# A chunk inverse in packed 32x32 blocks, with VectorE's block transposes and a corner product

## The chip, the cores and the metric
The kernel runs on one core of a Trainium2 chip: TensorE (matmuls and weight loads), VectorE, ScalarE, GpSimd, and SyncE, which issues most DMAs. The metric is the device time of one execution in microseconds (us). Lower is better.

## The reference
The program is two transformer blocks on 512 tokens of width 1024. The change touches one stage of the second block, the RWKV-7 mixer, and in it the delta-rule recurrence. Per head (16 heads, N = 64) and token, with a state of 64 x 64:

```python
sa = jnp.einsum('bhvk,bhk->bhv', state, -kk_t)
state = (state * w_t[:, :, None, :] + sa[..., None] * (kk_t * a_t)[:, :, None, :]
         + v_t[..., None] * k_t[:, :, None, :])
return state, jnp.einsum('bhvk,bhk->bhv', state, r_t)
```

It runs over the tokens forward and backward (d = 0 and d = 1 below). The kernel doesn't step through tokens. It cuts the 512 tokens into NCH = 8 chunks of CH = 64. Inside a chunk the values of `sa` depend on one another through a strictly triangular 64 x 64 matrix L, so that the chunk needs an inverse of I + L; then eight serial steps carry the state from chunk to chunk. All of it is float32.

## The kernel before
Work is laid out by lane: `pe_*`, `act_*`, `dve_*` and `pool_*` write the instruction streams of TensorE, ScalarE, VectorE and GpSimd. A lane is in order; between lanes there are semaphores (`wait_ge`, `then_inc`). Two heads share the 128 partitions, so the scan has eight blocks b of two heads.

For each block there are five kinds of work, each a generator that yields between its parts: head (h: decays and rates), rows (r: operands turned to token rows), middle (m: chunk products, masks, the inverse, and one product `g1`), advance (a: the eight serial steps of three parts) and tail (t: normalisation and gate). `stages` runs them as a software pipeline: in step b it runs the advance of block b, the middle and rows of b + 1, the head of b + 2 and the tail of b - 1. In what order their parts stand in a lane's stream is written out by hand, in the strings of `ORDER`: one letter is one part. Steps go from b = -2 to 6; `pe_last` and its like finish the last block beside the output projection.

The inverse is in `pe_middle`, `act_middle`, `dve_middle` and `pool_middle`. A block has 16 matrices (8 chunks, 2 directions) of two heads each, 64 x 64. It works by levels: from the inverse of diagonal blocks of size n it makes that of blocks of size 2n. GpSimd writes I + L (`R.LM`) and its 2 x 2 diagonal part (`R.XT`), VectorE turns that (`R.X`). Then a level has two products: Y = mask * (LM x X), where TensorE writes a PSUM bank and VectorE masks it into `R.Y`, and X' = XT x Y, copied by ScalarE into `R.X`; for XT, TensorE turns X against the identity (`pe_turned_pairs`, line 2940) and ScalarE copies it. There are five levels, and the last writes the turned result directly. All products are on 64 x 64 tiles: `pe_heads` (line 2878) uses the two on the diagonal of the array, `pe_quarter` (line 2902) all four.

A float32 product that is written once appears in the trace as two matmuls, each with its weight load; a transposition by TensorE appears as one. Counts in the rows are recorded matmuls.

Of the kernel before, what the change touches and what calls it, by code (L numbers as in the profile page):

```python
# [10 lines left out]
ALU = mybir.AluOpType  # L11
# [19 lines left out]
NH = 16  # L31
NCMP = 31
CH = 64
NCH = S // CH
LEVELS = (2, 4, 8, 16, 32)
DECAY = math.exp(-0.5)
# [124 lines left out]
def memory(nc, I, out):  # L161
# [18 lines left out]
    def three(ap, b):  # L180
        return ap.rearrange("p (a b) -> p a b", b=b)
# [189 lines left out]
    R.X = a.take3(2 * NCH, CH)  # L371
    lows = [area(f"scan_low{j}", SLOT0 + 3 * UNIT + (SPLIT0["w_ro"] + j) % 3 * UNIT, UNIT) for j in range(3)]
    R.Y, R.XT = three(lows[0], CH), [three(q, CH) for q in lows[1:]]
# [24 lines left out]
    a = Shelf("scan_c", W3 + 4 * NB * S, END - W3 - 4 * NB * S)  # L398
    R.wg = [a.take3(2, P) for _ in range(2)]

    R.lm = a.take(2 * 6 * CH).rearrange("p (d l a) -> p d l a", d=2, l=6)
# [2432 lines left out]
def pool_rwkv_in(g, pool, first):  # L2834
    R, I = g.R, g.I
    for q in range(QT):
        pool.wait_ge(g.at("stream_new", "mlp0_out", q))
        pool.e.dma_start(I["kept_x"][q * P:(q + 1) * P, :], g.x[:, q, :]).then_inc(*pool.up("x_stored", ("x_kept",), by=16))
    fence(g, pool, "mlp0")
    pool.wait_ge(g.at("filled", ("w_rk", NB - 1)))  # L2840
    for dst, src in ((R.eye, I["eyes"][:, 0:CH]), (R.centre, I["eyes"][:, CH:P]), (R.rm, I["starts"][0, :].partition_broadcast(P))):
        pool.e.dma_start(dst, src).then_inc(*pool.up("head_landed", ("head_consts",), by=16))
    pool.e.memset(R.e1, 1.0).then_inc(*pool.up("pool_set", ("e1_set",)))
    for k in range(NB - 3, NB):
        for event in split_events(("mix", 3, k)):
            pool.wait_ge(g.at(*event))
    for dst, src in ((R.lm, I["levels"].rearrange("p (d l a) -> p d l a", d=2, l=6)),
                     (R.mM, I["maskM"].rearrange("p (d a t) -> p d a t", d=2, a=2))):
# [15 lines left out]

def packed(ap):
    return ap.rearrange("p (a b) -> p a b", b=CH)


def both(ap):
# [36 lines left out]
    return ps[:, n * CH:(n + 1) * CH]  # L2906


def pe_to_pairs(g, pe, key, left, right):

    banks = [bank(g, pe, key + (h,)) for h in range(2)]
    for u in range(2 * NCH):
        for h in range(2):
            m = pe_quarter(pe, block(banks[h], u // 2), left[:, u, :], right[:, u, :], h, u % 2)
    m.then_inc(*pe.up("pe_inverse", ("filled", key + (0,)), ("filled", key + (1,))))


def pe_to_heads(g, pe, key, left, right, cross=0):

    banks = [bank(g, pe, key + (j,)) for j in range(2)]  # L2920
# [4 lines left out]
    m.then_inc(*pe.up("pe_inverse", ("filled", key + (0,)), ("filled", key + (1,))))  # L2925


def pe_last_turned(g, pe, key, left, right):

    banks = [bank(g, pe, key + (d,)) for d in range(2)]  # L2930
    for u in range(2 * NCH):
        m = pe_heads(pe, block(banks[u // NCH], u % NCH), left[:, u, :], right[:, u, :], cross=1)
    m.then_inc(*pe.up("pe_inverse", ("filled", key + (0,)), ("filled", key + (1,))))


def pe_turned_pairs(g, pe, key, src):

    banks = [bank(g, pe, key + (j,)) for j in range(2)]
    for n in range(NCH):
        m = pe.e.transpose(banks[n // 4][:, n % 4 * P:(n % 4 + 1) * P], src[:, 2 * n:2 * n + 2, :].rearrange("p a t -> p (a t)"), g.ident)  # L2940
    m.then_inc(*pe.up("pe_inverse", ("filled", key + (0,)), ("filled", key + (1,))))

ORDER = {"pe": "mmmaamtaharramarmtammahammahamrtmamamarmaamamaamatammahammaa",
         "act": "thttttrrrrrthrthmmhhtmmhhmtamhmmmmmmhrhhmmhmmmmmmmh",
         "dve": "mmmammammmahmatmamamaahammattrrattmamhrahahahamamaahahahmamahhhamhta",
         "pool": "mmmmrtthhthh"}


def stages(lane, head, rows, middle, advance, tail):
# [222 lines left out]
def pe_middle(g, pe, b):  # L3174
# [17 lines left out]
    for d in range(2):  # L3192
        pe.wait_ge(g.at("xt", b, 0, d))

    L = R.LM
    for name, left, right in (("y", L, R.X), ("x", XT, R.Y)):
        for d in range(2):
            if name == "y":
                pe.wait_ge(g.at("unit_added", b, d))
                pe.wait_ge(g.at("x", b, 0, d))  # L3200
            else:
                pe.wait_ge(g.at("y", b, 1, d))
            ps = bank(g, pe, (name, b, 1, d))
            for u in range(8 * d, 8 * d + 8):
                m = pe_heads(pe, ps[:, u % 8 * CH:(u % 8 + 1) * CH], left[:, u, :], right[:, u, :])
            m.then_inc(*pe.up("pe_inverse", ("filled", (name, b, 1, d))))
            yield
    for level in range(2, 6):
        for j in (1, 0):
            pe.wait_ge(g.at("x", b, level - 1, j))  # L3210
        pe_to_heads(g, pe, ("y", b, level), L, lambda n: R.X[:, n, :])
        yield
# [9 lines left out]
        for j in (1, 0):  # L3222
            pe.wait_ge(g.at("y", b, level, j))
            pe.wait_ge(g.at("xt", b, level - 1, j))
        if level < 5:
            pe_to_pairs(g, pe, ("x", b, level), XT, R.Y)
        else:
            pe_last_turned(g, pe, ("xt", b, level), R.Y, XT)
        yield


def act_middle(g, act, b):
    R, o = g.R, b % 2

    def whole(name, dst, d, level):
        key = (name, b, level, d)
        drain_copy(g, act, key, dst[:, 8 * d:8 * d + 8, :], packed(filled(g, act, key)[:, :]), key)
# [9 lines left out]
    for d in range(2):  # L3247
        whole("x", R.X, d, 1)
        yield
    for level in range(1, 6):  # L3250
        if 1 < level < 5:
            yield from both(("x", b, level), lambda j: by_two(R.X, j))
        yield from both(("xt", b, level), lambda j: R.XT[o][:, 8 * j:8 * j + 8, :])
        if level == 2:
            yield from both(("g1", b), lambda j: by_two(R.G1[o], j))


def dve_middle(g, dve, b):
# [20 lines left out]
    for d in range(2):  # L3279
# [4 lines left out]
    for d in range(2):  # L3284
        ps = packed(filled(g, dve, ("y", b, 1, d))[:, :])
        dve.e.tensor_tensor(R.Y[:, 8 * d:8 * d + 8, :], ps, R.lm[:, d, 1, :].unsqueeze(1).broadcast_to((P, NCH, CH)), ALU.mult).then_inc(
            *dve.up("dve_middle", ("y", b, 1, d), ("drained", ("y", b, 1, d))))
        yield
    for level in range(2, 6):
        for j in range(2):  # L3290
            key = ("y", b, level, j)
            mask = R.lm[:, :, level, :].unsqueeze(2).broadcast_to((P, 2, NCH // 2, CH))
            by_d = "p (d n) t -> p d n t"
            dve.e.tensor_tensor(by_two(R.Y, j).rearrange(by_d, d=2), packed(filled(g, dve, key)[:, :]).rearrange(by_d, d=2), mask,
                                ALU.mult).then_inc(*dve.up("dve_middle", key, ("drained", key)))
            yield


# [7 lines left out]
def pool_middle(g, pool, b):  # L3306
# [3 lines left out]
    for d in range(2):  # L3310
        u = slice(8 * d, 8 * d + 8)
        pool.wait_ge(g.at("masked_first", b, d))
        if b:
            pool.wait_ge(g.at("filled", ("y", b - 1, 5, 1)))
        pool.e.tensor_tensor(R.LM[:, u, :], R.LK[:, 0, u, :], R.eye.unsqueeze(1).broadcast_to((P, NCH, CH)), ALU.add).then_inc(
            *pool.up("pool_middle", ("unit_added", b, d)))
        yield
        pool.wait_ge(pool.newest)
        pool.e.tensor_tensor(R.XT[o][:, u, :], R.LM[:, u, :], R.lm[:, d, 0, :].unsqueeze(1).broadcast_to((P, NCH, CH)), ALU.mult).then_inc(
            *pool.up("pool_middle", ("xt", b, 0, d)))  # L3320
        yield

# [730 lines left out]
def _constants():  # L4053
# [19 lines left out]
    lv = [[np.tile(m + eye, (2, 1)) for m in ms] for ms in ([lv[0]] + [m.T for m in lv[1:]], [lv[0].T] + lv[1:])]  # L4073
    c["eyes"] = np.tile(np.concatenate([eye, eye - 1.0 / CH], 1), (2, 1)).astype(f)
    c["levels"] = np.stack([np.stack(ms, 1) for ms in lv], 1).astype(f).reshape(P, -1)
# [79 lines left out]
```

## Time and profile before

| what | us |
|---|---|
| time, median of three runs (2752.3 to 2756.83) | 2752.92 |
| span of the profiled execution | 2756.4 |
| the run nearest to it, taken as the profiled execution's own time | 2756.83 |
| TensorE busy (share of the span) | 2667.7 (97%) |
| VectorE busy | 1462.7 (53%) |
| ScalarE busy | 1216.7 (44%) |
| mean granted TensorE clock, of 1 | 0.996 |

The page gives the span from the first to the last instruction; the time of a run has what lies around it. Busy time of TensorE is from start to modelled end of pipelined matmuls, so a busy TensorE isn't one at its peak, and matmuls overlap: 64 matmuls of 218 ns each can stand in 1.1 us. "issue" as a releaser is time in which the engine waited for nothing that the profile shows.

### The profile page before, as it was taken

The page shows a single profiled execution, that of the slowest core. Times are in us where ns is not written, and L with a number is a line of the kernel's source. Part 1 is how long each engine was busy: PE and PEld are TensorE (multiplying, and loading weights), DVE is VectorE, ACT ScalarE, POOL GpSimd, SP SyncE. Part 2 cuts the span into 40 slices and gives each one's busy share as a digit, 9 for nine tenths or more (in the row PEclk, how much of TensorE's full clock was granted, in tenths as well). Part 3 has the DMA queues.
Part 4 walks back from the last instruction along what each step waited for, and adds up shares of the span by engine and source line. Part 5 has one row for each costly group of instructions (what it writes and reads, how often), then busy time and mean ns, then how long its engine had stood idle before and what let it go on. Part 6 is the DMA issues. An engine that isn't in the chain of part 4 may idle for free. (4 is left out here: it accounts for less than half of the span.)

```text
span 2756.4 us, 50710 instructions
## 1 busy us (share of the span) xinstructions
PE 2667.7 (97%) x21832; PEld 2128.7 (77%) x21832; DVE 1462.7 (53%) x2371; ACT 1216.7 (44%) x2081; POOL 302.9 (11%) x261
## 2 busy tenths in 40 slices
PE   8999999999999999999999999999888988999999
PEld 7887567788888888886488888887676766788887
DVE  3536874744353323444754243497678775652343
ACT  4334763632243222333844233475566765542332
POOL 0023650000000000001200001100222321000000
PEclk9999999999999999999999999999999999999999
DMA  5222002233223232332122223322000001332231
GB/s 188 98 77 93 1 24 92 77 129 112 95 92 110 97 104 95 115 105 86 58 100 103 96 92 107 107 77 93 10 6 11 8 7 66 109 114 92 92 107 62
DMA packets 38717, 227.92 MB, mean 83 GB/s; under 512 B 4400, under 2 KB 8496, under 8 KB 14944
## 3 DMA queue, kind: packets, MB, share of 16 engines
q1 hardware_dynamic: 32720, 201.86, 21.2%
q0 software_dynamic: 5776, 22.82, 2.4%
q8 instruction: 174, 2.85, 0.4%
q14 instruction: 47, 0.39, 0.0%
HBM read 220.41 MB, written 4.26 MB: 82 GB/s over the span
## 5 line engine op out<-in xcount | busy, mean ns | idle before, releaser
L504 DVE TENSOR_TENSOR weights_lo<-ring,weights_hi 128x1024 fp32r<-128x1024 f32 x347 | 428.1, 1234 | 661.2 <-ACT weights_hi L497 656.2
L497 ACT ACTIVATE weights_hi<-ring 128x1024 fp32r<-128x1024 f32 x346 | 364.0, 1053 | 494.2 <-PE bank L729 280.7
L553 PE MATMUL bank<-h_hi,weights_hi 128*128 128x512 f32 x384 | 150.1, 391 | 0.0
L727 PE MATMUL bank<-weights_hi,mlp_p_hi 128*128 128x512 f32 x384 | 149.6, 389 | 0.0
L554 PE MATMUL bank<-h_lo,weights_hi 128*128 128x512 f32 x384 | 149.5, 389 | 0.0
L728 PE MATMUL bank<-weights_lo,mlp_p_hi 128*128 128x512 f32 x384 | 149.4, 389 | 0.0
L729 PE MATMUL bank<-weights_hi,mlp_p_lo 128*128 128x512 f32 x384 | 149.4, 389 | 0.0
L555 PE MATMUL bank<-h_hi,weights_lo 128*128 128x512 f32 x384 | 149.4, 389 | 0.0
L553 PE MATMUL bank<-mlp_h_hi,weights_hi 128*128 128x512 f32 x336 | 130.7, 389 | 0.0
L554 PE MATMUL bank<-mlp_h_lo,weights_hi 128*128 128x512 f32 x336 | 130.7, 389 | 0.0
L555 PE MATMUL bank<-mlp_h_hi,weights_lo 128*128 128x512 f32 x336 | 130.7, 389 | 0.0
L2570 DVE TENSOR_TENSOR mlp<-mlp 128x512 f32<-128x512 f32 x64 | 44.3, 692 | 115.1 <-ACT mlp L2528 115.1
L553 PE MATMUL bank<-ffn_h_hi,weights_hi 128*128 128x512 f32 x248 | 96.5, 389 | 0.0
L554 PE MATMUL bank<-ffn_h_lo,weights_hi 128*128 128x512 f32 x248 | 96.5, 389 | 0.0
L555 PE MATMUL bank<-ffn_h_hi,weights_lo 128*128 128x512 f32 x248 | 96.5, 389 | 0.0
L553 PEld LDWEIGHTS bank<-h_hi,weights_hi 128*128 128x128 f32 x384 | 72.1, 188 | 18.6 <-issue 3.6
L555 PEld LDWEIGHTS bank<-h_hi,weights_lo 128*128 128x128 f32 x384 | 72.1, 188 | 15.1
L729 PEld LDWEIGHTS bank<-weights_hi,mlp_p_lo 128*128 128x128 f32 x384 | 72.1, 188 | 14.9
L727 PEld LDWEIGHTS bank<-weights_hi,mlp_p_hi 128*128 128x128 f32 x384 | 72.1, 188 | 14.9
L728 PEld LDWEIGHTS bank<-weights_lo,mlp_p_hi 128*128 128x128 f32 x384 | 72.1, 188 | 14.9
L554 PEld LDWEIGHTS bank<-h_lo,weights_hi 128*128 128x128 f32 x384 | 72.1, 188 | 14.6
L1005 ACT ACTIVATE scan_low<-bank 128x512 f32<-128x512 f32 x80 | 43.4, 595 | 87.2 <-PE bank L2940 66.5
(849 smaller groups left out, 6799.4 us busy)
## 6 DMA issues: line engine op xcount, KB each, us to landing
ring<-in_w_m SPq DMA_DIRECT2D x64, 1024.0 KB, 4.8
ring<-in_w_mb SPq DMA_DIRECT2D x24, 1024.0 KB, 4.8
ring<-in_w_fi SPq DMA_DIRECT2D x22, 1024.0 KB, 4.8
ring<-in_w_fo SPq DMA_DIRECT2D x10, 1024.0 KB, 4.8
ring<-in_w_a SPq DMA_DIRECT2D x7, 1024.0 KB, 4.9
attn_bias<-scratch POOLq DMA_DIRECT2D x16, 448.0 KB, 4.5
ring<-in_w_rg SPq DMA_DIRECT2D x5, 1024.0 KB, 4.9
ring<-in_w_v SPq DMA_DIRECT2D x4, 1024.0 KB, 10.8
```

Of the source, the lines that this page charges most:

```text
L497: act.e.activation(halves(g, s)[0], raw, ACT.Copy).then_inc(*act.up("act_unit_high", ("high", s)))
L504: lane.e.tensor_tensor(lo, raw, hi.bitcast(F32), ALU.subtract).then_inc(*lane.up(f"{lane.name}_unit_low", ("low", s)))
L553: pe.e.matmul(ps[:, :], hi, xh, start=k == 0, stop=False, skip_group_check=True)
L554: pe.e.matmul(ps[:, :], hi, xl, start=False, stop=False, skip_group_check=True)
L555: m = pe.e.matmul(ps[:, :], lo, xh, start=False, stop=k == kt - 1, skip_group_check=True)
L727: pe.e.matmul(ps[:, :], xh, hi, start=k == 0, stop=False, skip_group_check=True)
L728: pe.e.matmul(ps[:, :], xh, lo, start=False, stop=False, skip_group_check=True)
L729: m = pe.e.matmul(ps[:, :], xl, hi, start=False, stop=k == kt - 1, skip_group_check=True)
L1005: return lane.e.activation(dst, src, ACT.Copy).then_inc(*lane.up("act_drained", *events))
L2570: dve.e.tensor_tensor(x, q, q, ALU.mult).then_inc(*dve.up("dve_squared", ("squared", layer, j, i), ("relu_read", layer, j, i)))
```

## The change
The first four levels, up to diagonal blocks of 32, are kept packed: of each 64 x 64 matrix only its two 32 x 32 diagonal blocks are held, so that two heads fill four strips of 32 partitions (`q` = 0 to 3) and the 16 matrices fill 16 x 32 = 512 columns, one PSUM bank. A product of a level, `pe_diagonal`, is 16 x 4 calls of 32 x 32 on the four tiles of the array's diagonal, into one bank. VectorE masks Y in one instruction of 512 columns; ScalarE copies X in one; XT is made by VectorE's transpose, which turns each 32 x 32 block in place, from `R.XP` into `R.XTP`. The last level is no longer a product of 64 x 64: `pe_swapped` multiplies Y by X turned, with the result in the strip of the other diagonal block, `pe_corner` multiplies the corner of LM by X, and `pe_joined` puts XT together in PSUM by products with unit blocks and one of corner and swapped. The constants `levels` shrink to 480 columns, and the four strings of `ORDER` are new.

```diff
@@ -2904,15 +2915,6 @@
-def pe_to_pairs(g, pe, key, left, right):
-    banks = [bank(g, pe, key + (h,)) for h in range(2)]
-    for u in range(2 * NCH):
-        for h in range(2):
-            m = pe_quarter(pe, block(banks[h], u // 2), left[:, u, :], right[:, u, :], h, u % 2)
...
@@ -2925,27 +2927,78 @@
-def pe_last_turned(g, pe, key, left, right):
-    banks = [bank(g, pe, key + (d,)) for d in range(2)]
-    for u in range(2 * NCH):
-        m = pe_heads(pe, block(banks[u // NCH], u % NCH), left[:, u, :], right[:, u, :], cross=1)
+def strip(q):
+    return slice(HALF * q, HALF * q + HALF)
+def diagonal(ap, n, q):
+    return ap[strip(q), n, strip(q % 2)]
+def pe_small(pe, out, left, right):
+    return pe.e.matmul(out, left, right, start=True, stop=True, skip_group_check=True)
+def pe_diagonal(g, pe, key, left, right):
+    ps = bank(g, pe, key)
+    for n in range(2 * NCH):
+        for q in range(4):
+            m = pe_small(pe, ps[strip(q), strip(n)], left(n, q), right(n, q))
+    m.then_inc(*pe.up("pe_inverse", ("filled", key)))
+def pe_swapped(g, pe, key, left, right):
+    ps = bank(g, pe, key)
+    for n in range(NCH):
+        for p in range(2):
+            for d in range(2):
+                frm, to = 2 * p + 1 - d, 2 * p + d
+                m = pe_small(pe, ps[strip(to), strip(n)], left[strip(frm), 8 * d + n, :], right[strip(frm), 8 * d + n, :])
+def pe_corner(g, pe, key, left, right):
...
+                m = pe_small(pe, ps[strip(q), strip(n)], left[strip(q), 8 * d + n, strip(1 - d)], right[strip(q), 8 * d + n, :])
+def pe_joined(g, pe, key):
...
+    for u in range(0, 2 * NCH, 2):
+        d, n = u // NCH, slot(u // NCH, u % NCH, 0)
+        aside = R.unit[:, 0:2 * HALF] if d == 0 else R.unit[:, HALF:3 * HALF]
+        for h in range(2):
+            for p in range(2):
+                out, q, e = block(banks[p], u // 2), 2 * p + d, 2 * p + 1 - d
+                own, other = strip(2 * (1 - h) + d), strip(2 * (1 - h) + 1 - d)
+                pe_small(pe, out[own, strip(d)], R.XP[strip(q), n + h, :], unit[strip(q)])
+                pe_small(pe, out[other], R.XP[strip(e), n + h, :], aside[strip(e)])
+        for h in range(2):
+            for p in range(2):
+                out, q = block(banks[p], u // 2), 2 * p + d
+                m = pe_small(pe, out[strip(2 * (1 - h) + d), strip(1 - d)], R.corner[strip(q), (n + h) % NCH, :], R.swapped[strip(q), (n + h) % NCH, :])
...
-def pe_turned_pairs(g, pe, key, src):
-    for n in range(NCH):
-        m = pe.e.transpose(banks[n // 4][:, n % 4 * P:(n % 4 + 1) * P], src[:, 2 * n:2 * n + 2, :].rearrange("p a t -> p (a t)"), g.ident)
-ORDER = {"pe": "mmmaamtaharramarmtammahammahamrtmamamarmaamaamamatammahammaa",
-         "act": "thttttrrrrrthrthmmhhtmmhhmtamhmmmmmmhrhhmmhmmmmmmmh",
-         "dve": "mmmammammmahmatmamamaahammattrrattmamhrahahahamamaahahahmamahhhamhta",
-         "pool": "mmmmrtthhthh"}
+ORDER = {"pe": "mmtaamamraharatramaamhmhamaramamtaamaaamaaamamamaa",
+         "act": "tttrthtrrtrrhtrhmhhthhmhmmmhhhhmmmmm",
+         "dve": "mammmammammatahmamaamhmamtahamrarmahtathatamahamahahahahahha",
+         "pool": "mmtmmrhth"}
@@ -3192,25 +3245,20 @@ (pe_middle)
-    for level in range(2, 6):
-        for j in (1, 0):
-            pe.wait_ge(g.at("x", b, level - 1, j))
-        pe_to_heads(g, pe, ("y", b, level), L, lambda n: R.X[:, n, :])
-        yield
-        pe_turned_pairs(g, pe, ("xt", b, level - 1), R.X)
+    for level in range(1, 5):
...
+        else:
+            pe.wait_ge(g.at("x", b, level - 1))
+        pe_diagonal(g, pe, ("y", b, level), first_of(R.LM), packed_of(R.XP) if level > 1 else first_of(R.X))
         yield
...
+        pe.wait_ge(g.at("y", b, level))
+        if level > 1:
+            pe.wait_ge(g.at("xt", b, level - 1))
+        pe_diagonal(g, pe, ("x", b, level), packed_of(R.XTP) if level > 1 else first_of(XT), packed_of(R.YP))
+        if level == 4:
+            pe_swapped(g, pe, ("swapped", b), R.YP, R.XTP)
         yield
+    pe.wait_ge(g.at("x", b, 4))
+    pe_corner(g, pe, ("corner", b), R.LM, R.XP)
+    yield
+    pe.wait_ge(g.at("swapped", b))
+    pe.wait_ge(g.at("corner", b))
+    pe_joined(g, pe, ("xt", b, 5))
+    yield
@@ -3281,18 +3332,16 @@ (dve_middle)
+    for level in range(1, 5):
+        key = ("y", b, level)
+        mask = R.lm[:, :, level - 1, :].unsqueeze(2).broadcast_to((P, 2, NCH, HALF))
+        dve.e.tensor_tensor(R.YP.rearrange(by_d, d=2), narrow(filled(g, dve, key)[:, :]).rearrange(by_d, d=2), mask, ALU.mult).then_inc(
+            *dve.up("dve_middle", key, ("drained", key)))
         yield
+        if level < 4:
+            dve.wait_ge(g.at("x", b, level))
+            dve.e.transpose(R.XTP, R.XP).then_inc(*dve.up("dve_middle", ("xt", b, level)))
             yield
@@ -3311,12 +3360,12 @@ (pool_middle)
-            pool.wait_ge(g.at("filled", ("y", b - 1, 5, 1)))
+            pool.wait_ge(g.at("filled", ("corner", b - 1)))
```

## Rows read from the trace of the kernel before

**Rows 1.** The page, busy time, share and count of instructions of each engine.
```profile
PE 2667.7 (97%) x21832; PEld 2128.7 (77%) x21832; DVE 1462.7 (53%) x2371; ACT 1216.7 (44%) x2081; POOL 302.9 (11%) x261
```

**Rows 2.** Stretches: us, PE, PEld, DVE, ACT, POOL busy (count), clock, DMA, GB/s.
```profile
1955.66:1995.50 39.84, 32.04 (x921) 26.29 (x923) 27.11 (x43) 23.75 (x40) 9.73 (x7) 0.96 0.06 16
1995.50:2279.80 284.30, 252.32 (x7912) 201.95 (x7912) 221.93 (x487) 186.84 (x306) 72.15 (x51) 0.98 0.03 8
2279.80:2327.00 47.20, 40.96 (x1322) 33.75 (x1315) 28.99 (x72) 26.45 (x43) 9.97 (x7) 0.96 0.09 29
...
2305.70:2319.11 13.41, 11.19 (x526) 9.99 (x521) 7.33 (x23) 5.43 (x10) 1.27 (x1) 1.00 0.05 15
```

**Rows 3.** The page, DMA queues: packets, MB, share of 16 engines.
```profile
q8 instruction: 174, 2.85, 0.4%
```

**Rows 4.** The same queue in the six steps, 1995.5 to 2279.8.
```profile
q8 instruction: 63, 1.03, 1.5%
```

**Rows 5.** Timeline of TensorE around two standstills: start, us, line, operation, count, idle before.
```profile
2121.46 0.29 PE L2902 MATMUL bank<-x,scan_c 64*64 64x64 f32 x6
2123.24 0.33 PE L2902 MATMUL bank<-x,scan_c 64*64 64x64 f32 x2 [1.49 <-issue]
...
2311.67 0.68 PE L2902 MATMUL bank<-scan_a,scan_b 64*64 64x64 f32 x31
2312.80 0.70 PE L2902 MATMUL bank<-scan_a,scan_b 64*64 64x64 f32 x33 [0.45 <-issue]
```

**Rows 6.** GB/s in 40 slices of 0.2 us, 2309 to 2317, then 2219 to 2227.
```profile
GB/s 0 0 0 0 0 0 0 82 0 0 0 0 0 0 0 0 0 0 0 0 0 0 0 0 82 0 0 0 0 0 0 0 0 0 0 0 0 0 0 0
...
GB/s 0 0 0 0 0 0 0 0 0 0 0 0 0 0 82 0 0 0 0 0 0 0 0 0 0 0 0 0 0 0 0 0 82 0 0 0 0 0 0 0
```

**Rows 7.** Groups of TensorE in the six steps: count, busy us, mean ns, idle before.
```profile
L2902 PE MATMUL bank<-scan_a,scan_b 64*64 64x64 f32 x1536 | 30.2, 226 | 2.7 <-issue 2.6
L2940 PE MATMUL bank<-consts,scan_a 128*128 128x128 f32 x192 | 27.5, 287 | 2.1 <-issue 1.8
...
L2902 PE MATMUL bank<-scan_low,scan_low 64*64 64x64 f32 x1152 | 22.3, 224 | 1.9 <-issue 1.8
```

**Rows 8.** The chain of waits, 2096 to 2143: start, us until the next piece, what.
```profile
2096.32 1.06 PE bank L2972 x2
...
2097.77 1.90 PE bank L3120 x16
...
2099.94 0.22 PE bank L3335 x8
...
2102.03 0.93 PE bank L2878 x32
...
2106.61 0.62 PE bank L2978
2107.24 0.42 PE bank L2978
...
2112.19 0.93 PE bank L2902 x64
...
2114.24 1.72 PE bank L3431 x4
2115.96 1.09 PE bank L2902 x64
...
2117.40 1.02 PE bank L2940 x8
...
2134.78 2.02 PE bank L2878 x62
...
2136.86 1.04 PE bank L2902 x33
```

**Rows 9.** Groups of VectorE and of ScalarE in the six steps.
```profile
L3294 DVE TENSOR_TENSOR scan_low<-bank,scan_c 128x512 f32<-128x512 f32 x48 | 32.3, 684 | 6.1 <-PE bank L2902 5.9
...
L1005 ACT ACTIVATE scan_low<-bank 128x512 f32<-128x512 f32 x60 | 32.6, 595 | 62.9 <-PE bank L2940 48.2 <-PE bank L2878 14.6
```

More of the change, by code:

```diff
@@ L33 @@
 CH = 64
+HALF = 32
 NCH = S // CH
@@ L370, in memory @@
     R.LK = a.take(2048).rearrange("p (a u t) -> p a u t", a=2, t=CH)
-    R.X = a.take3(2 * NCH, CH)
+    wide = a.take(2 * NCH * CH)
+    R.X, R.XP = three(wide, CH), three(wide[:, 0:512], HALF)
+    R.corner, R.swapped = (three(wide[:, 512 + 256 * j:768 + 256 * j], HALF) for j in range(2))
     lows = [area(f"scan_low{j}", SLOT0 + 3 * UNIT + (SPLIT0["w_ro"] + j) % 3 * UNIT, UNIT) for j in range(3)]
-    R.Y, R.XT = three(lows[0], CH), [three(q, CH) for q in lows[1:]]
+    R.YP, R.XTP = (three(lows[0][:, 512 * j:512 * (j + 1)], HALF) for j in range(2))
+    R.XT = [three(q, CH) for q in lows[1:]]
     a = Shelf("scan_head", W3 + 2 * NB * S, 2 * NB * S)
@@ L399, in memory @@
     R.wg = [a.take3(2, P) for _ in range(2)]
-    R.lm = a.take(2 * 6 * CH).rearrange("p (d l a) -> p d l a", d=2, l=6)
+    R.levels = a.take(2 * 6 * CH)
+    R.first = R.levels[:, 0:128].rearrange("p (d t) -> p d t", d=2)
+    R.lm = R.levels[:, 128:384].rearrange("p (d l t) -> p d l t", d=2, l=4)
+    R.unit = R.levels[:, 384:480]
     R.mM = a.take(4 * CH).rearrange("p (d a t) -> p d a t", d=2, a=2)
@@ L2846, in pool_rwkv_in @@
             pool.wait_ge(g.at(*event))
-    for dst, src in ((R.lm, I["levels"].rearrange("p (d l a) -> p d l a", d=2, l=6)),
+    for dst, src in ((R.levels[:, 0:480], I["levels"]),
                      (R.mM, I["maskM"].rearrange("p (d a t) -> p d a t", d=2, a=2))):
@@ L3193, in pe_middle, with first_of, packed_of @@
         pe.wait_ge(g.at("xt", b, 0, d))
[L3195 to L3198, printed above, removed]
+    def first_of(ap):
+        return lambda n, q: diagonal(ap, n, q)
+    def packed_of(ap):
+        return lambda n, q: ap[strip(q), n, :]
+    for level in range(1, 5):
+        if level == 1:
+            for d in range(2):
                 pe.wait_ge(g.at("unit_added", b, d))
                 pe.wait_ge(g.at("x", b, 0, d))
[L3201 to L3206, printed above, removed]
[L3207 to L3213 removed]
+        else:
+            pe.wait_ge(g.at("x", b, level - 1))
+        pe_diagonal(g, pe, ("y", b, level), first_of(R.LM), packed_of(R.XP) if level > 1 else first_of(R.X))
         yield
@@ L3246, in act_middle @@
         act.wait_ge(g.at("advanced", b - 2))
-    for d in range(2):
-        whole("x", R.X, d, 1)
+    for level in range(1, 5):
+        key = ("x", b, level)
+        drain_copy(g, act, key, R.XP, narrow(filled(g, act, key)[:, :]), key)
         yield
[L3250 to L3253, printed above, removed]
         if level == 2:
             yield from both(("g1", b), lambda j: by_two(R.G1[o], j))
+    for name, dst in (("swapped", R.swapped), ("corner", R.corner)):
+        drain_copy(g, act, (name, b), dst, narrow(filled(g, act, (name, b))[:, 0:NCH * HALF]), (name, b))
+        yield
+    yield from both(("xt", b, 5), lambda j: by_two(R.XT[o], j))
 def dve_middle(g, dve, b):
@@ L3283, in dve_middle @@
         yield
[L3284 to L3287, printed above, removed]
-        yield
[L3289 to L3295, printed above, removed]
+    by_d = "p (d n) t -> p d n t"
+    for level in range(1, 5):
+        key = ("y", b, level)
+        mask = R.lm[:, :, level - 1, :].unsqueeze(2).broadcast_to((P, 2, NCH, HALF))
+        dve.e.tensor_tensor(R.YP.rearrange(by_d, d=2), narrow(filled(g, dve, key)[:, :]).rearrange(by_d, d=2), mask, ALU.mult).then_inc(
+            *dve.up("dve_middle", key, ("drained", key)))
+        yield
+        if level < 4:
+            dve.wait_ge(g.at("x", b, level))
+            dve.e.transpose(R.XTP, R.XP).then_inc(*dve.up("dve_middle", ("xt", b, level)))
             yield
@@ L4072, in _constants @@
     eye = np.eye(CH)
-    lv = [[np.tile(m + eye, (2, 1)) for m in ms] for ms in ([lv[0]] + [m.T for m in lv[1:]], [lv[0].T] + lv[1:])]
+    first = [np.tile(m + eye, (2, 1)) for m in (lv[0], lv[0].T)]
+    lv = [np.tile((m + eye)[0:HALF, 0:HALF], (4, 1)) for ms in ([m.T for m in lv[1:5]], lv[1:5]) for m in ms]
+    none = np.zeros((P, HALF))
     c["eyes"] = np.tile(np.concatenate([eye, eye - 1.0 / CH], 1), (2, 1)).astype(f)
-    c["levels"] = np.stack([np.stack(ms, 1) for ms in lv], 1).astype(f).reshape(P, -1)
+    c["levels"] = np.concatenate(first + lv + [none, np.tile(np.eye(HALF), (4, 1)), none], 1).astype(f)
     fw = np.tile(np.concatenate([s < t, s <= t], 1), (2, 1))
```

29 lines of the change are left out of this document (14 added, 15 removed).

## The prediction
> **What bounds the kernel now.** I read the page first, then the time stretches of the scan stage, then the instruction queue, then TensorE's timeline where it stands still without a releaser. The page says that TensorE is busy 97% of the span with 21832 matmuls and as many weight loads [rows 1]; VectorE and ScalarE have 53% and 44%, so a saving on them alone is worth nothing unless TensorE waits for it. The change touches only the scan stage. Its eight blocks start their chunk products some 47 us apart; the six steps in which all five stages run together last 284.30 us, 47.4 us each, with 7912 / 6 = 1319 recorded matmuls a step and TensorE busy 89% [rows 2]. The step before them (no advance yet) lasts 39.8 us, the one after them (no head) 47.2 us [rows 2].
>
> Busy time hides what TensorE is short of. The page counts 174 packets of instructions on one queue, 2.85 MB [rows 3]. TensorE has 2 x 21832 matmuls and weight loads, and some 1000 waits that are recorded by themselves, in all 44.7 thousand: 2.85 MB over that is 64 bytes each, and 44.7 thousand / 174 is 257. So each packet holds 256 TensorE instructions, 128 matmuls with their loads. In the six steps 63 packets come, 63 x 256 / 6 = 2688 instructions a step [rows 4], which is 2 x 1319 and 50 waits.
>
> Now the standstills. In the middle of eight equal matmuls of one step of the advance, without any wait between them, 1.49 us pass with "issue" as the releaser; in the middle of 64 matmuls of one inverse product, 0.45 us [rows 5]. The bytes moved per 0.2 us around the second show one 16 KB packet in the 8th slice (2310.4 to 2310.6) and the next in the 25th (2313.8 to 2314.0): work resumes at 2312.80, 2.3 us after a packet begins to move, and the next packet begins 1.1 us after that, so 3.4 us apart; in the other stretch they are 18 slices, 3.6 us, apart [rows 6]. One packet seems to be fetched at a time, and asked for when the one before it is entered. The fastest 13.4 us of the scan hold 512 matmuls (the row's 526 has those that overlap its edges), four packets, 3.35 us each [rows 2], though the matmuls themselves follow one another at 64 in 0.93 us [rows 8], which would be 1.9 us a packet. I take 3.5 us as the least time of 256 TensorE instructions. Today's average is 47.4 / 10.5 = 4.5 us a packet: the limit bites only in places.
>
> By the Trainium skill (Runtime: NRT & Kernel Launch, Instruction fetch mechanics) the crossing of such a 16 KiB boundary is mostly hidden, and the same section gives blocks of 256 instructions; rows 5 and 6 agree with the block and not with "hidden" where matmuls are this small. By "hidden" the change comes out as the first rival below.
>
> **The change, part by part.** All per step, recorded matmuls.
> Removed from TensorE: four levels of first factors, 256 matmuls, four turnings, 32, the middle second factors, 192, the level-1 products, 64 and 64, the last one, 64: 672 in all; three groups hold 480 of them, 1536/6, 192/6 and 1152/6 [rows 7]; the other 192 are on line 2878. Work: the four x 64 at 0.93 to 1.0 us, 3.9; turnings 4 x 1.02, 4.1 (8 in 1.02); three x 64, 2.9; level 1, four times 32 at 0.93 (29 ns each, two tiles in turn), 3.7; the last, 2.0 [rows 8]: 16.6 us.
> Added: eight diagonal products of 64 calls, each recorded twice, 1024 matmuls; swapped 32 calls, 64; corner 32, 64; joined 8 x 12 calls, 192: 1344 in all, twice what goes. Nothing in the trace is 32x32. A 128-column matmul on four tiles takes 27 ns in a row (8 in 0.22), a 64-column one 14.6 (64 in 0.93) [rows 8], so time follows columns and 32 columns would give 7.3 ns; the other end is that nothing is gained below 64 columns, 14.6. I take 1.0 us for a diagonal product of 128 (ends 0.93 and 1.87), 0.5 each for swapped and corner, 1.9 for joined, of which a third has 64 columns: 10.9 us (ends 10 and 20). A change of tile size has no row of its own; two products of 64 equal matmuls, each behind full-width ones, take 0.93 and 1.09 us [rows 8], so I put it between 0 and 0.16 us, 0.1 with about 12 more of them, 1.2 us.
> As work alone TensorE would thus win 16.6 - 10.9 - 1.2 = 4.5 us a step.
> ScalarE goes from 18 copies of 595 ns to eight, two of them of half the size; VectorE goes from ten masks of 684 ns to four, and gains three block transposes of a mask's size, which lie beside the next diagonal product [rows 9]. GpSimd's waits get another event, its work is the same. Neither engine is the bound today and both get lighter, so I count nothing for them; if the inverse chain were late, each level would still be shorter than now. The reordered steps move no DMA; only the constants' load is one piece of 480 columns for 768, before the scan, beside the w_r products: nothing.
>
> **The instructions.** The step's stream grows from 2688 to 2688 + 2 x 672 = 4032 instructions, 15.75 packets. At 3.5 us each that is 55.1 us, if every packet takes just its least time. It can't: units with few instructions and long matmuls overrun their packet. Per step these are kk2 1.06, decay and rate 2 x 1.04, token turnings 1.90, bonus 1.12, variance 2 x 1.06, gates 1.72, chunk products 4 x 1.04: 14.1 us in 332 instructions [rows 8] (the bonus is the time from 2112.19 + 0.93 to 2114.24, the variance is taken as kk2, which has the same 2 x 512 columns). At the packet rate these have only 332 / 256 x 3.5 = 4.5 us. The surplus, 9.6 us, is hidden under a fetch only where a light product shares the packet. A diagonal product is 256 instructions, always one whole packet's worth, in 1.0 us; in the new order the four chunk products, the variances, three of the four r steps and one of the three h steps stand ahead of the first of them, where they hide nothing, and the rest between them. I take half as hidden: 55.1 + 4.8 = 59.9 us a step, 12.5 more than 47.4. Ends: all hidden and 3.35 us a packet, 52.8; none hidden, 64.7.
> Step without advance: 921 matmuls [rows 2] become 1593, with waits 3240 instructions, 12.7 packets, 44.3 us; a share of the surplus of its heavy units on top, 46: 6 more than 39.8. Last step: as the six, without head: 58 for 47.2, 11 more.
> Sum: 6 x 12.5 + 6 + 11 = 92 us. The profiled execution has a span of 2756.4 us, the nearest run is 2756.83, 0.4 around it: 2757 + 92 = 2849. That execution was 3.9 over the median of the runs, 2752.92, so the median becomes 2845 us.
>
> **Rivals.**
> 1. Fetches hidden (the engine's queue or an earlier request absorbs them). Then the work counts: 4.5 us less in each of the six steps, and where the chain of levels is exposed (first step, VectorE and ScalarE between products) about 4 to 6: -33, 2720 us. For it: only two of the quoted places stand still, and today 4.5 us a packet leaves slack. Against it: 3.35 us is the least of four packets in a row, in a stretch whose matmuls could run twice as fast. 12%.
> 2. Small matmuls have a price of their own: the four diagonal tiles don't overlap, or a start costs more than its columns. Two tiles at 64 columns give 0.93 us for 32, 29 ns each [rows 8], and if 32-column matmuls took 27 ns each, 1344 take 36.3 us, in place of 16.6: a step of 47.4 + 19.7 + 1.2 = 68.3, over all eight +167, 2920 us. Against it: quarter tiles overlap today, 14.6 ns. 7%. The Trainium skill (TensorE: Matmul & The Clock Gate, section on 56 ns) says that start-to-start never drops below about 25 ns; the trace has 14.6 ns on quarter tiles, so it does not hold for them. By its figure, as an estimate, 1344 x 25 = 33.6 us, 2900.
> 3. The limit is real but lower: where a whole step presses on it, packets are asked for while the engine still works off what it has queued, and come 3.0 us apart. 15.75 x 3.0 = 47.3 us, and 0 to 3 us of the surplus on top: 2755 to 2775 us. For it: a packet is under way only 2.3 us before work resumes [rows 5, 6], and the 1.1 us before that might overlap. Against it: with the queue full it didn't, in any of the four packets of 3.35 us. 5%.
> The forecast has 76%.
>
> **Numbers.** Range: low end, 52.8 a step, 6 x 5.4 + 3 + 6 = +41, 2794; high end, 64.7, 6 x 17.3 + 9 + 16 = +129, 2882. That leaves out rival 1, rival 2 and most of 3, so I put 2790 to 2885. 0.2%, about what such a measurement tells from no change, is 5.5 us. Faster 0.12 (rival 1), same 0.03, slower 0.85. The point where it turns: a step gains if a packet costs under 47.4 / 15.75 = 3.0 us.
>
> **What would show it.** 5.25 more instruction packets a step, 42 in the scan. Packets 3.4 to 3.9 us apart through most of a step, with TensorE's pauses "issue" in the middle of diagonal products, tens of us in total, and busy share down from 89% to about two thirds. A diagonal product that crosses no boundary takes about 1 us. Steps of 58 to 62 us. The granted clock, 0.98 in the six steps now, may dip as TensorE idles; that would lengthen the heavy units. It would be wrong if packets come under 3 us apart, or if a diagonal product without a pause takes over 3 us.

## The result and the profile after

The changed kernel takes 2903.83 us (median of four runs, 2901.57 to 2908.2) against 2753.3 us: slower, ratio 1.0546 with a 95% interval of 1.0533 to 1.0559, or 151 us. Forecast were 92 us more and 2790 to 2885. The direction and the 42 packets came; the size did not. The two profiled executions, 2756.83 and 2901.57 us, are 145 us apart; every sum over steps below is of these two.

The page of the changed kernel, TensorE's busy time and count, and its instruction queue [rows 1, 3]:

```profile
PE 2719.9 (94%) x27208; PEld 2158.5 (74%) x27208; DVE 1456.0 (50%) x2347; ACT 1176.8 (41%) x2001; POOL 306.7 (11%) x261
...
q8 instruction: 216, 3.54, 0.5%
```

TensorE has 5376 matmuls more, 8 x 672, and the queue 216 packets for 174. Its busy share fell from 97 to 94% of the span while the kernel got slower: it waits.

The same stretches as [rows 2], from chunk products to chunk products, and the packets of the six steps [rows 4]:

```profile
1953.78:2002.85 49.07, 32.74 (x1599) 26.30 (x1599) 27.25 (x40) 18.66 (x30) 10.76 (x7) 0.74 0.05 15
2002.85:2402.67 399.82, 296.07 (x11936) 227.08 (x11933) 216.17 (x469) 158.25 (x249) 75.09 (x51) 0.75 0.03 7
2402.67:2470.00 67.33, 50.58 (x1982) 39.32 (x1983) 27.76 (x69) 22.25 (x35) 11.80 (x9) 0.70 0.08 24
...
q8 instruction: 94, 1.54, 1.6%
```

A step is now 66.6 us for 47.4 (forecast 59.9), with 15.7 packets (forecast 15.75), the first 49.1 for 39.8. The last step has 67.3 us for 47.2 (forecast 58). VectorE and ScalarE have less to do, as forecast. TensorE is busy for 74% of the six steps, where it was 89% (forecast two thirds). The column to look at is the one before the last two, the granted clock: 0.75 where it was 0.98. The trace has two levels of it, 1.0 (2.4 GHz) and 0.5 (1.2 GHz), so TensorE spends half of the stage at 1.2 GHz.

TensorE's timeline, from 2148 to 2157, a diagonal product with no packet boundary in it and what follows [rows 5]:

```profile
2148.39 1.29 PE L2942 MATMUL bank<-scan_a,scan_b 32*32 32x32 f32 x128
2149.61 0.34 PE L2913 MATMUL banks<-scan_c,scan_low 64*64 64x64 f32 x8
...
2150.37 0.34 PE L2913 MATMUL banks<-scan_c,scan_b 64*64 64x64 f32 x7 [0.19 <-DVE scan_c L3452]
2152.24 0.35 PE L2913 MATMUL banks<-scan_c,scan_b 64*64 64x64 f32 x9 [1.53 <-issue]
...
2152.63 1.14 PE L2942 MATMUL bank<-scan_low,scan_low 32*32 32x32 f32 x111
2156.09 0.47 PE L2942 MATMUL bank<-scan_low,scan_low 32*32 32x32 f32 x17 [2.32 <-issue]
2156.49 1.22 PE L3031 MATMUL bank<-rwkv,scan_head 64*128 64x512 f32 x1
2156.50 1.22 PE L3034 MATMUL bank<-rwkv,scan_head 64*128 64x512 f32 x1
2157.50 1.06 PE L3031 MATMUL bank<-rwkv,scan_head 64*128 64x512 f32 x1
```

The product itself is quick: its 128 matmuls take 1.22 us to the next instruction, 9.5 ns each, where I had put 1.0. Two groups on, the stream stops within a batch of 16 for 1.53 us and resumes at 2152.24; at about 2153.8 it stops again, within a product, for 2.32 us, and resumes at 2156.09, 3.85 us after it resumed before. From the one resumption to the other stand 128 matmuls and their loads: one packet. This holds for the whole of the six steps: counted over TensorE's recorded instructions (matmuls, loads and waits), its 53 stops in "issue" of over 0.6 us all stand at index 193 or 194 modulo 256, at the same place of each 256. The last lines are the decay products, two pairs that took 0.62 and 0.42 us [rows 8]; here the pairs start 1.01 us apart. From 2154.8 to 2161.6 the granted clock is 0.5.

The bytes per 0.2 us from 2150 to 2158 [rows 6], and TensorE's waits for "issue" in the six steps (us in all, times, longest):

```profile
GB/s 0 0 0 0 0 0 0 0 0 0 0 0 0 0 0 0 0 82 0 0 0 0 0 0 0 0 0 0 0 0 0 0 0 0 0 0 82 0 0 0
```
```profile
PE bank L2942 <- issue: 64.1, 46, 2.5
PE banks L2913 <- issue: 8.9, 5, 2.2
PE bank L2913 <- issue: 5.9, 5, 1.7
PE banks L2889 <- issue: 4.6, 4, 1.5
```

The packets are 19 slices, 3.8 us, apart; the one in the 18th slice (from 2153.4) is followed by work at 2156.09, 2.7 us later. In the six steps 83.5 us of TensorE's idle time end in "issue" (the four lines), 13.9 a step; before it was 9.9 in all, with 5.9 on line 2902 alone:

```profile
PE bank L2902 <- issue: 5.9, 8, 1.6
```

The step adds up. Before: 42.1 busy, 1.7 issue, 3.1 VectorE, the rest 0.5. After: 49.3 busy, 13.9 issue, 3.3 waits for VectorE, 0.1. The step has 19.2 us more: 12.3 more of waits for instructions and 7.3 more of busy time, although the work became lighter, with 0.2 more for VectorE and 0.4 less of the rest.

### The profile page after: what moved, and what is told of

Its sections match the earlier page's. It is cut to its first block and busy times, and to the rows that moved or that the text cites. A ratio compares the mean times of both kernels' runs of the same rounds, so it can differ in the third digit from the quotient of the medians.

```text
span 2899.6 us, 61338 instructions
## 1 busy us (share of the span) xinstructions
PE 2719.9 (94%) x27208; PEld 2158.5 (74%) x27208; DVE 1456.0 (50%) x2347; ACT 1176.8 (41%) x2001; POOL 306.7 (11%) x261
## 5 line engine op out<-in xcount | busy, mean ns | idle before, releaser
L2942 PE MATMUL bank<-scan_a,scan_b 32*32 32x32 f32 x4608 | 64.8, 215 | 29.8 <-issue 27.1
L2942 PEld LDWEIGHTS bank<-scan_a,scan_b 32*32 32x32 f32 x4608 | 57.1, 127 | 46.2 <-issue 37.6
L1012 ACT ACTIVATE scan_a<-bank 128x512 f32<-128x512 f32 (+1 forms) x48 | 25.3, 526 | 146.8 <-PE bank L2942 146.8
L562 PEld LDWEIGHTS bank<-h_hi,weights_lo 128*128 128x128 f32 x384 | 72.1, 188 | 14.9
L734 PEld LDWEIGHTS bank<-weights_hi,mlp_p_hi 128*128 128x128 f32 x384 | 72.1, 188 | 14.9
```

Of the source, the lines that this page charges most:

```text
L562: m = pe.e.matmul(ps[:, :], lo, xh, start=False, stop=k == kt - 1, skip_group_check=True)
L734: pe.e.matmul(ps[:, :], xh, hi, start=k == 0, stop=False, skip_group_check=True)
L2942: return pe.e.matmul(out, left, right, start=True, stop=True, skip_group_check=True)
```

## Experiments

Times are medians; ratios are to the kernel before, timed beside it on the same chip. For all but e10 the row of its six steps is shown (columns as in rows 2); "clock" is the column before the last two. The code of the edits is shortened, with "..." for what is left out.

### Does the number of instructions do it: e1, e5, e6, e7

e1 issues each 64-column product of the inverse as two of 32 columns:

```diff
-    return pe.e.matmul(out[into], left[rows], right[rows], ...)
+    for e in range(2):
+        m = pe.e.matmul(out[into, 32 * e:32 * e + 32], left[rows], right[rows, 32 * e:32 * e + 32], ...)
```

> The kernel before, with each 64-column matmul of the inverse issued as two of 32 columns, on the same 64x64 tiles, in the old order; same arithmetic, no packed blocks. 640 more recorded matmuls a block, 1280 instructions, 5 packets, 40 in all (174 to 214). Theory (256 TensorE instructions take at least 3.5 us, and the clock falls when TensorE waits for them): steps of 60 to 67 us, 2860 to 2905 us in all. Rival (the loss is in the 32x32 tiles, the new chain of levels or the new order): only the columns' work counts, which is the same; 2753 to 2790 us.

Measured 2923.21 us, ratio 1.0616 (1.0598 to 1.0633), above both ranges. 214 packets, as counted, but the split isn't free:

```profile
2009.25:2416.20 406.95, 357.16 (x11749) 305.52 (x11749) 224.93 (x487) 188.51 (x306) 70.39 (x51) 0.92 0.03 7
```

TensorE is busy for 357 us where it was 252. On 64x64 tiles in turn over the whole array a 32-column matmul starts 14.9 ns after the last (median of the batches at full clock without a stop), no less than one of 64 columns, 14.9; so e1 adds work as well and doesn't tell the theories apart. It shows a thing by the way: between the 14.9 ns of the old kernel and the changed kernel's 8.6, fewer columns alone gain nothing; the difference comes with the smaller tile.

e5 and e6 add instructions with next to no work, e7 the same work with next to no instructions, ahead of each of the twelve inverse products:

```diff
+    for k in range(n):    # e5: 28, e6: 14
+        q = slice(32 * (k % 4), 32 * (k % 4) + 32)
+        pe.e.matmul(ps[q, 0:8], g.ident[q, 0:32], g.bd[q, 0:8], ...)
...
+    pe.e.matmul(ps[:, 0:234], g.ident, ..., ...)    # e7, one call
```

> The kernel before, with 28 needless float32 matmuls of 32x32 by 8 columns ahead of each of the twelve inverse products of a block, into the bank that the product overwrites: 336 calls, 672 recorded, 1344 instructions a block, just what the change adds, on the diagonal tiles at 8.7 ns or less each (5.8 us of work a step). Instruction theory: packets 174 to 216; steps of 56 to 62 us, 2820 to 2880 us in all. Rival (work and chain alone): 5.8 us a step, about +45, 2800 us at most.

> Half of that dose, 672 instructions a block, 21 packets more. Instruction theory: a packet has 4.5 us on average before and 3.6 with this, so that the first half uses up what slack there is and costs less than the second: +25 to +50 us, 2780 to 2805. Rival (work alone): +23, half of the full dose.

> The control: the same added work in few instructions. One needless float32 matmul of 128x128 by 234 columns, 0.49 us, ahead of each of the twelve products; 48 instructions a block instead of 1344, 5.8 us of work a step. Instruction theory: +35 to +48 us, 2790 to 2800, below the full dose of tiny ones. Rival (work alone): the same as the full dose.

Measured: e5 2918.51 us, 1.0624 (1.0595 to 1.0653); e6 2811.52, 1.0222 (1.0205 to 1.0239); e7 2798.23, 1.0178 (1.0163 to 1.0194). In this order:

```profile
2008.15:2417.57 409.42, 345.27 (x11946) 279.35 (x11945) 225.25 (x487) 188.72 (x306) 70.43 (x51) 0.87 0.03 7
```
```profile
2005.69:2331.28 325.59, 295.51 (x9930) 237.66 (x9929) 224.10 (x487) 188.41 (x306) 71.02 (x51) 0.95 0.03 8
```
```profile
2000.88:2315.70 314.82, 294.39 (x8056) 221.52 (x8056) 223.91 (x487) 188.40 (x306) 71.00 (x51) 1.00 0.03 7
```

The old kernel, in the old order and form, with the change's number of instructions, comes to about the change's time: 68.2 us a step for 66.6. That the two are so near is in part chance, since e5 also carries more work (345 us busy for 296) at a higher clock, with 45 us of "issue" for 83.5. What counts is the control: against the kernel before, 2750.32 in these runs, e5 adds 168 us and e7, the same work in few instructions, 48. So some 120 us come from the packets and what they bring with them (216 in e5, 176 in e7). The dose is convex: less half the control's work each time, the first 21 packets cost 61 - 24 = 37 us, the next 21 cost 107 - 24 = 83. The first half fills the slack. An obvious rival is the change between 32x32 and 64x64 tiles ahead of each product, which e7 has not; but e5 and e6 have the same number of such changes, so they can't make the 83. e7 came inside its range, and the rival of work alone falls; the upper bounds for e5 and e6 were too low by 39 and 7 us. The clock goes along: 0.87 in e5, 0.95 in e6, 1.00 in e7.

e8 takes the instructions away from the changed kernel. All operands of the inverse but those of the last corner product are bfloat16, and a bfloat16 call is recorded as one matmul and one load (22088 matmuls in all for 27208, the 640 a block that were expected):

```diff
-    drain_copy(g, act, key, R.XP, narrow(filled(g, act, key)[:, :]), key)
+    drain_copy(g, act, key, R.XPb, narrow(filled(g, act, key)[:, :]), key)    # XPb, YPb, XTPb, LMb: bfloat16
```

> The changed kernel with the inverse's operands (LM, X, XT, Y and the unit blocks) rounded to bfloat16, so that each call is recorded once; the last corner product stays float32. Same blocks, tiles, order and chain of levels, 640 recorded matmuls a block less than the change, about 10.7 packets a step (174 to 176 in all). It leaves out precision. Instruction theory: the packed form without its instructions is as good as its work, 4 to 7 us a step less than before: 2700 to 2745 us, clock 0.95 or more in the six steps. Rival (the loss is in the new order and chain of levels): 2850 or more.

Measured 2760.59 us, 1.0037 (1.0022 to 1.0052), packets 176. The row of its six steps and those of the first two of them:

```profile
1987.84:2276.52 288.68, 228.29 (x8093) 164.75 (x8093) 217.39 (x470) 156.47 (x249) 71.19 (x51) 0.78 0.03 8
...
1987.84:2030.88 43.04, 33.13 (x1342) 25.81 (x1343) 32.84 (x75) 20.45 (x35) 9.56 (x7) 0.82 0.03 7
2030.88:2084.48 53.60, 41.53 (x1351) 28.79 (x1351) 36.76 (x80) 26.95 (x43) 11.31 (x8) 0.72 0.03 8
```

All but 10 of the 151 us are gone, with the blocks, the tiles, the chain of levels and the order unchanged; that rival falls. e8 doesn't take instructions away alone: it also takes away their work, 640 matmuls a block of 8.6 ns, at most 5.5 us a step or 44 in all, by far not the whole. But both ranges missed: it isn't faster than before, and its clock is 0.78 where 0.95 or more was expected. The second step, with a clock of 0.72, takes 10.6 us more than the first with 0.82 (the first also has no tail to do). The steps after the first, whose work is the same, take 53.6, 46.6, 44.0, 53.1 and 48.4 us at clocks of 0.72, 0.79, 0.85, 0.72 and 0.78: the long ones have the low clock, though these rows alone don't say which makes which.

### What the clock costs: e2, e3, e9, e13, e10, e12

All put a needless float32 matmul of 512 columns ahead of each diagonal product: on the full array (e2 one, e3 two), on one 32x32 tile (e9 one, e13 two), or in four pieces inside the product (e10). e12 is e8 with e2's filler.

```diff
     ps = bank(g, pe, key)
+    pe.e.matmul(ps[:, :], g.ident, g.bd.unsqueeze(1).broadcast_to((P, 4, P)), ...)    # e2; e3 twice
...
+    pe.e.matmul(ps[0:32, :], g.ident[0:32, 0:32], g.bd[0:32].unsqueeze(1).broadcast_to((32, 4, P)), ...)    # e9; e13 twice
...
+        if n % 4 == 0:    # e10, in the loop over n
+            pe.e.matmul(ps[:, 32 * n:32 * n + P], g.ident, g.bd, ...)
```

> The changed kernel with one needless float32 matmul of 128x128 by 512 columns (4 instructions, 1.06 us at full clock) ahead of each of the eight diagonal products of a block, into the bank that the product then overwrites. 64 of them, 68 us of added work. Theory (packets leave TensorE idle, its clock falls to half for half of the stage, and the long matmuls pay for that): the filler lies in the packet waits, the granted clock of the six steps rises from 0.75 to over 0.9, and the time falls by 20 to 45 us, to 2860 to 2885. Rival A (the clock costs nothing since packets bound the stage): 2900 to 2912. Rival B (TensorE's own work bounds it): 2960 to 2975.

> As the one before with two such matmuls ahead of each diagonal product, 2.1 us, 136 us of added work in all. A packet of 3.5 us has 1.2 us of diagonal product, so 2.1 more still fit where a packet holds nothing else. Theory: clock near 1, 2855 to 2890, within 15 us of the one with a single filler. Rival B: 3030 or more.

> The changed kernel with the single filler of e2, but on one 32x32 tile (32 rows, 32 columns of weights, 512 columns moving): the same instructions and about the same time, a sixteenth of the array. If the clock follows how much of the array works, it stays at 0.75 in the six steps and the added 8 us a step are paid in part: 2910 to 2945. If it follows only whether TensorE is busy: 0.85 and 2900 to 2910, as e2.

> The changed kernel with two of the slim fillers of e9 (one 32x32 tile, 512 columns) ahead of each diagonal product: the instructions and the added time of e3, whose six steps had a clock of 0.89 and took 427 us. Clock theory: the clock stays near 0.75, and the kernel is 20 to 30 us slower than e3 (16 us for 0.10 in the first pair): 2955 to 2968. Rival (the first pair differed by something else than the clock): 2930 to 2945, as e3.

Measured: e2 2905.71 us, 1.0548 (1.0532 to 1.0564); e3 2935.79, 1.0662 (1.0645 to 1.0679); e9 2922.06, 1.0615 (1.0599 to 1.0631); e13 2972.8, 1.079 (1.0751 to 1.0828). Their six steps, in the order e2, e9, e3, e13:

```profile
2006.41:2406.04 399.63, 324.77 (x12034) 221.42 (x12029) 217.25 (x469) 158.54 (x250) 76.81 (x51) 0.85 0.03 7
```
```profile
2006.57:2422.42 415.85, 347.21 (x12033) 238.62 (x12028) 217.29 (x469) 158.99 (x250) 76.78 (x51) 0.75 0.03 7
```
```profile
2009.58:2436.59 427.01, 357.36 (x12128) 233.32 (x12125) 216.39 (x469) 158.03 (x249) 76.80 (x51) 0.89 0.03 7
```
```profile
2022.03:2467.21 445.18, 389.17 (x12131) 246.51 (x12125) 216.23 (x469) 158.25 (x249) 76.74 (x51) 0.76 0.02 6
```

e2 and e9 have the same number of instructions and nearly the same filler time at full clock (1.06 and 1.01 us); the one uses the whole array, the other a sixteenth. The clock is 0.85 and 0.75, the six steps 16.2 us apart, and e9's clock is the lower although its TensorE was busy for 83% of the time and e2's for 81%. e3 and e13 repeat it: 0.89 and 0.76, 427 and 445 us, 18 apart (37 over the whole kernel, of which 13 in the first step, with a clock of 0.96 and 0.65). Both pairs give about 1.5 us per 0.01 of clock, so the 0.23 that the change lacks against the kernel before are worth some 35 us in the six steps. That is an estimate, and a high one, since the fillers themselves take longer at the lower clock: they are busy for 60.8 and 65.1 us in the first pair, 101.9 and 112.5 in the second. Without that the pairs give 1.1 and 0.6 us per 0.01, or 14 to 26 us.

e2 also shows how empty the waits are: 51 us of added work in six steps, and the same 399.6 us as without. Its expected gain of 20 to 45 us didn't come, and the clock rose to 0.85, not over 0.9. The time lies in the range of its rival A, by which the clock costs nothing; e2 alone can't refute that, only e9 beside it does. That what the clock gave was taken by the filler is the reading which fits both. e9 came inside its range. e3 missed both of its ranges (the theory's by 46 us, with a clock of 0.89 for "near 1"); e13 came 5 us above the theory's, and its rival falls.

> The changed kernel with the filler in four pieces of 128 columns (about 0.9 us a product in all) inside each diagonal product, ahead of each quarter, with 1.5 more packets a step. Clock theory: pieces on both sides of a packet wait hold the clock as well as e2 does, 0.85 to 0.9, and the time is 2890 to 2915. If packets alone count: +1.5 x 3.5 us a step, 2940 to 2950.

Measured 2931.07 us, 1.0646 (1.0627 to 1.0665), clock 0.85 in the six steps, 220 packets. That lies between the two expectations: the clock came, the time didn't. Whether the instructions of the 32 pieces a step or the changes of tile inside a product ate it was not tested. Inconclusive on either.

> The changed kernel with bfloat16 operands of e8 and one full-array filler of 1.06 us ahead of each diagonal product, 68 us of added work. Its steps at a clock of 0.85 took 43 to 44 us and those at 0.72 took 53. Clock theory: the filler lifts the clock from 0.78 to 0.9 or more and pays for itself: 2735 to 2765, no slower than e8's 2761. Rival (the clock costs nothing): 2790 to 2828.

Measured 2769.74 us, 1.0061 (1.0046 to 1.0076), clock 0.91 in the six steps, which are 46.7 to 50.8 us long and no longer 43 to 54:

```profile
1989.82:2285.37 295.55, 257.42 (x8193) 167.78 (x8188) 220.72 (x470) 158.43 (x250) 75.44 (x51) 0.91 0.03 8
```

The added 68 us cost 9 (7 if each is taken against the kernel before on its own chip); the rival falls, but 5 us over the range, the filler doesn't pay for itself.

### What one packet is worth: e4, e14

```diff
-            pe_diagonal(g, pe, ("y", b, level), ...)
+        if level not in (2, 3):
+            pe_diagonal(g, pe, ("y", b, level), ...)    # and so the X product, the mask, the copy and the transpose
```

Both leave out part of the inverse, levels 2 and 3. e14 adds e3's two fillers ahead of each diagonal product that is left.

> The changed kernel without levels 2 and 3 of the inverse (their four diagonal products, masks, copies and block transposes are left out; the places in the order stay). 1024 instructions less a step, 4 packets, 32 in all (216 to 184). Theory (a packet costs 3.5 to 4.2 us): 112 to 135 us less than 2904, 2770 to 2792. Rival (the products cost their own work, 1.2 us at full and 1.9 at half clock): 40 to 60 us less, 2845 to 2865.

> The changed kernel without levels 2 and 3 of the inverse, as e4, with two full-array fillers ahead of each of the four diagonal products that stay: 8.5 us of added work a step, 68 us in all. e4 has a clock of 0.75, 56.7 us a step for 11.7 packets. Clock theory: the clock rises to 0.88 or more and gives back a good part: 2820 to 2845. Rival (the clock is not what held e4): 2860 to 2892.

Measured: e4 2823.92 us, 1.0248 (1.0233 to 1.0263), 80 us less than the change for 32 packets, 2.5 each: between the two expectations, both wrong. e14 2841.2, 1.0322 (1.0298 to 1.0347), inside the theory's range, with a clock of 0.85 for the 0.88 expected. The six steps of e4 and of e14:

```profile
1996.41:2336.43 340.02, 252.01 (x8864) 187.98 (x8861) 205.36 (x445) 151.02 (x237) 72.60 (x51) 0.75 0.03 7
```
```profile
1993.63:2347.95 354.32, 282.87 (x8962) 190.44 (x8957) 205.23 (x445) 150.70 (x236) 72.60 (x51) 0.85 0.03 7
```

With 11.7 packets, 41 us at 3.5, a step of e4 takes 56.7: packets no longer bind it through, and it is still 9.3 us over the old kernel with TensorE busy no longer than there (42.0 us a step for 42.1), although four products fewer are done. The waits hold those 9.3: "issue" takes 47.7 us in the six steps, 8.0 a step for 1.7, and VectorE 39.7, 6.6 a step for 3.1; that second one is new, the change had 3.3. The clock is as low as in the change, 0.75, with 48 us of "issue" for 83.5. In e14 the clock rose to 0.85 and 68 us of added work cost 17 (20 against the kernel before on its own chip). So packets and clock can't be priced side by side: in e4 fewer packets didn't bring the clock back, and the work that was left stayed longer than at full clock.

### A version that beats both: e11

This is the old form with the inverse's operands in bfloat16, turned by a product with a bfloat16 identity. It leaves out precision.

```diff
-        m = pe.e.transpose(banks[n // 4][...], src[...], g.ident)
+        m = pe.e.matmul(banks[n // 4][...], src[...], g.R.identb, ...)    # LMb, Xb, Yb, XTb: bfloat16
```

> The kernel before with the inverse's operands rounded to bfloat16 and turned by a product with a bfloat16 identity; same blocks, order and chain. 320 recorded matmuls a block less, 8.0 packets a step for 10.5. It leaves out precision. Theory: less work (some 7 us a step of the 16.6) and fewer packets: 2690 to 2725 us, unless the clock falls. Rival (the advance and VectorE set the step once TensorE is lighter): 2725 to 2750.

Measured 2741.07 us (2740.6 to 2741.46), 0.9956 (0.994 to 0.9973): 12 us under the kernel before, by the rival's range.

```profile
1990.03:2265.86 275.83, 221.56 (x5980) 164.51 (x5981) 222.12 (x488) 186.01 (x308) 71.61 (x51) 0.83 0.03 7
```

It has 7.8 packets a step and hardly a wait for one (1.5 us of "issue" in the 277 us from 1993 to 2270), but VectorE and ScalarE end 51 us of TensorE's idle time there (20.6 in the six steps before) and the clock is 0.83. So the clock is low here without waits for instructions: idle time behind other engines stands beside it as well. Of its old 64x64 products at full clock the bfloat16 matmuls start 8.6 ns apart, where the float32 ones took 14.9.

## Why the prediction was right in its direction and wrong in its size

- **Packets of 256 instructions, fetched one at a time.** Right. That their number costs time is shown from both sides: e5 puts the change's instructions into the old kernel and costs 120 us more than e7, the same work in few instructions; e8 takes them out of the changed kernel and comes back to within 10 us of the old time. The stops at a fixed index modulo 256 show the packet. That one is fetched at a time is read from two places: a packet begins to move 1.2 us after work has resumed (2153.4 after 2152.24, and 1.1 us in the kernel before), and work goes on 2.7 us after that, once the packet before is used up.
- **Count, 4032 instructions and 15.75 packets a step.** Right: 94 in six steps, 15.7, and 42 in all.
- **3.5 us a packet as the least.** Right in kind: in the six steps the 93 intervals between packets of the changed kernel lie between 3.3 and 7.6 us, 16 of them under 3.5, 45 under 3.9, none under 3.3. But the forecast sign, 3.4 to 3.9 us "through most of a step", holds for less than half of them.
- **The work of the new form.** 1.2 us for a diagonal product at full clock where I had 1.0, 1.6 us a step too little. The reason given was wrong: I took time to follow columns. e5's 8-column matmuls take 8.7 ns and the 32-column ones 8.6, and e1's 32-column ones on 64x64 tiles take the 14.9 of the 64-column ones.
- **The surplus of the heavy units, 4.8 us a step.** This is the step that failed. A step of 66.6 us has 11.5 over the 55.1 of its packets, where 4.8 was put. The term had two parts, and neither held. Its size was worked out from durations at full clock ("The granted clock, 0.98 in the six steps now, may dip as TensorE idles; that would lengthen the heavy units" stands in the last part, without a price, and outside of the range). In the trace of the change, with its clock of 0.75, the same units (chunk products, kk2, decay and rate, turnings, bonus, variance, gates) keep TensorE busy for 17.9 us a step, where it was 14.2 before (14.1 in the forecast), so that their surplus is 13.4 and not 9.6. And "half as hidden" was a guess: half of 13.4 makes a step of 61.8. For the other 4.8 us more of the surplus must lie open, or the lighter products, longer at the lower clock too, overrun packets as well; no run tells these apart. Busy time as a whole was to fall by 4.5 us a step by the lighter work and rose by 7.3.
- **How the missing 59 us divide.** The six steps hold 6 x (66.6 - 59.9) = 40, the first 3, the last 9, in all 52. The other 7 are, but for 1 us of rounding, not in the steps: the profiled executions are 145 us apart, the medians 151. By e2 and e9, e3 and e13 the clock is worth some 14 to 35 us in the six steps, an estimate; the 1.6 us a step of diagonal work is at most 10, where it isn't hidden. The rest stays open. How much of the surplus a packet wait hides wasn't tested by itself: no run moved the heavy units in the order.
- **Rivals.** The first (fetches hidden) falls with e5. The second (a price per small matmul of 27 ns) falls: 8.6 ns. The third (3.0 us a packet) falls: in the six steps of the changed kernel no interval was under 3.3. The Trainium skill's "mostly hidden" for the crossing of a boundary (Runtime: NRT & Kernel Launch, Instruction fetch mechanics) is not what these runs show for matmuls this small: 83.5 us of "issue" in 399.8 us.

## What to carry to other kernels

Count instructions beside work. In this kernel 256 TensorE instructions (128 matmuls with their loads; a float32 call is two of each) came in no less than 3.3 us, and in the six steps mostly in 3.5 or more (3.2 was the least in any run). Where a stretch has work for less than that in 256 instructions, expect it to be bound by their delivery: here some 14 us of TensorE work a step in place of 16.6 (the forecast's sum with the measured 1.2 us a product), in twice the calls, made the kernel 151 us slower. The sign is "issue" ahead of a matmul in the middle of a batch that waits for nothing, at distances of 256 instructions and multiples of it. And look at the granted clock with it: in the change it was 0.75 beside 83.5 us of such waits, and the heavy units took 17.9 us a step for 14.2. A stall forecast from durations at full clock was too low here.

## What the runs showed of the hardware that I had not expected

- The price of a float32 matmul went by the tile here, not by the columns: 32x32 tiles 8.6 ns with 32 columns (the change) and 8.7 with 8 (e5), 64x64 tiles 14.9 with 64 (before) and 14.9 with 32 (e1); all are medians of batches at full clock without a stop. It doesn't hold up to 128 columns: on 64x64 tiles those take 26.9 in the kernel before. At half clock the 32x32 ones take 13.3 (the change, e5), not twice 8.6. That the weight load sets it is a guess; no run had matmuls without loads.
- Fillers of equal number and nearly equal time gave a granted clock of 0.85 (e2) and 0.89 (e3) on the full array, and of 0.75 (e9) and 0.76 (e13) on one 32x32 tile, although TensorE was busy for a larger share of the six steps in the latter (83 and 87% for 81 and 84%).
- Bfloat16 halved the recorded instructions of a call and brought the price of one at full clock to 7.5 ns on 32x32 tiles (e8) and, from 14.9, to 8.6 on 64x64 tiles (e11).
